# Delta net: output squares on ScalarE, gate product on VectorE, root product on GpSimd, and another order of units within a beat

## What was changed

In the output part, ScalarE reads PSUM bank 6 and writes its squares instead of a copy; VectorE multiplies bank 6 with the gate, then sums the squares; GpSimd multiplies by the root in place of VectorE. Bank 6 is therefore released (`s_o`) by VectorE in step 15 for units 16 to 31, in place of ScalarE in step 14. The buffer `of` is no longer used. For all units, the level-0 joined product on VectorE reads Z from PSUM in place of `Mb` in SBUF, and so waits for TensorE's step 3; the two products for `kqg` on GpSimd become one with a broadcast source. In a beat, VectorE takes step 15 before step 11, and GpSimd takes step 17 first.

```diff
--- before.py
+++ after.py
@@ -264,7 +264,7 @@
         Rb = [A.alloc("Rb%d" % i, [128, 4, 128], BF16) for i in range(2)]
         Yv = [A.alloc("Yv%d" % i, [128, 4, 128], BF16) for i in range(2)]
         Vn = [A.alloc("Vn%d" % i, [128, 4, 128], BF16) for i in range(2)]
-        of = A.alloc("of0", [128, 512], F32)
+        A.alloc("of0", [128, 512], F32)
         og = A.view("gbc", [128, 512], F32)
         oq = A.view("gbc", [128, 512], F32, at=2048)
         oy = [A.alloc("oy%d" % i, [128, 4, 128], BF16) for i in range(2)]
@@ -337,7 +337,7 @@
             sem("e_" + k) for k in ("dp", "dx", "gm", "ep", "ex", "d2", "qk", "m", "kq", "kg", "gi"))
         l_z, l_y, l_v, l_c = sem("l_z"), sem("l_y"), sem("l_v"), sem("l_c")
         s_z, s_p1, s_y, s_p2, s_v, s_p3, s_s, s_po, s_o = (sem("s_" + k) for k in ("z", "p1", "y", "p2", "v", "p3", "s", "po", "o"))
-        o_sq, o_ms, o_ln, o_rs, o_g, o_y, o_t, o_e = (sem("o_" + k) for k in ("sq", "ms", "ln", "rs", "g", "y", "t", "e"))
+        o_sq, o_ms, o_ln, o_rs, o_y, o_t, o_e = (sem("o_" + k) for k in ("sq", "ms", "ln", "rs", "y", "t", "e"))
         ep_mm, ep_sq, ep_rs, ep_rc, ep_st, ep_ad = (sem("ep_" + k) for k in ("mm", "sq", "rs", "rc", "st", "ad"))
         m_o, m_a1, m_s1, m_x1, m_n1, m_h1 = (sem("m_" + k) for k in ("o", "a1", "s1", "x1", "n1", "h1"))
         m_t2, m_tp, m_t3 = ([sem("m_%s%d" % (k, i)) for i in range(2)] for k in ("t2", "tp", "t3"))
@@ -982,9 +982,9 @@
             d_, s_ = n % 2, n // 2
             return d_, s_, (s_ if d_ == 0 else 15 - s_)
 
-        def beats(e, work):
+        def beats(e, work, turn=lambda r: r):
             for g in range(4 * NU + 16):
-                for n in reversed(range(max(0, (g - 19 + 3) // 4), min(NU - 1, g // 4) + 1)):
+                for n in sorted(range(max(0, (g - 19 + 3) // 4), min(NU - 1, g // 4) + 1), key=lambda n: turn(g - 4 * n)):
                     work(e, n, g - 4 * n)
 
 
@@ -1129,7 +1129,6 @@
             act.sem_inc(ph["act"], 1)
             begin(act, "dn")
             act_dn(act)
-            act.wait_ge(o_g, 16)
             act_mid(act)
             for tg in range(2):
                 for i in range(NFI if tg == 0 else 0, NFF):
@@ -1288,8 +1287,8 @@
                 else:
                     m = n - 16
                     if m:
-                        act.wait_ge(o_g, m)
-                    act.copy(out=of, in_=bank(6)).then_inc(s_o, 1)
+                        act.wait_ge(o_ms, m)
+                    act.activation(out=oq, in_=bank(6), func=AF.Square).then_inc(o_sq, 1)
             elif r == 16 and s_ >= 8:
                 m = n - 16
                 act.wait_ge(o_ms, m + 1)
@@ -1490,8 +1489,8 @@
                     dve_product(dve, h, bank(2 * FILL[h][1] + 1))
 
         def dve_dn(dve):
-            beats(dve, dve_unit)
-            dve.wait_ge(o_y, 16)
+            beats(dve, dve_unit, lambda r: 8 if r == 15 else r)
+            dve.wait_ge(o_ms, 16)
             dve.sem_inc(ph["dve"], 1)
 
         def dve_unit(dve, n, r):
@@ -1509,12 +1508,12 @@
                     dve.wait_ge(l_y, upto(LY, n - 2, 3))
                 dve.tensor_tensor(out=Mb[n % 2], in0=gm[:, :, 0, :], in1=heads(D2[n % 2]), op=ALU.mult).then_inc(e_m, 1)
             elif r == 3:
-                dve.wait_ge(e_m, n + 1)
+                dve.wait_ge(l_z, upto(LZ, n, 3))
                 if n >= 2:
                     dve.wait_ge(l_y, upto(LY, n - 2, 4))
                 else:
                     dve.wait_ge(s_z, 4)
-                dve.tensor_tensor(out=joined(Vb[:, 7 * d_, :, :], d_, 0), in0=joined(Mb[n % 2], d_, 0), in1=bc(joined(lmask(d_, 0), d_, 0).unsqueeze(1), [128, 4, 64, 1]), op=ALU.mult).then_inc(l_v, 1)
+                dve.tensor_tensor(out=joined(Vb[:, 7 * d_, :, :], d_, 0), in0=joined(heads(bz(n)), d_, 0), in1=bc(joined(lmask(d_, 0), d_, 0).unsqueeze(1), [128, 4, 64, 1]), op=ALU.mult).then_inc(l_v, 1)
             elif 4 <= r <= 9:
                 k = r - 3
                 dve.wait_ge(l_z, upto(LZ, n, r))
@@ -1532,16 +1531,11 @@
             elif r == 15 and s_ >= 8:
                 m = n - 16
                 dve.wait_ge(o_sq, m + 1)
-                if m >= 4:
-                    dve.wait_ge(o_y, m - 3)
+                if m:
+                    dve.wait_ge(o_y, m)
+                dve.tensor_tensor(out=og, in0=bank(6), in1=gate_s[:, t, :], op=ALU.mult).then_inc(s_o, 1)
                 dve.tensor_reduce(out=small[:, 4 * (m % 4):4 * (m % 4) + 4], in_=heads(oq), axis=AX.X, op=ALU.add).then_inc(o_ms, 1)
-            elif r == 17 and s_ >= 8:
-                m = n - 16
-                dve.wait_ge(o_rs, m + 1)
-                dve.wait_ge(o_g, m + 1)
-                if m >= 2:
-                    dve.wait_ge(o_t, m - 1)
-                dve.tensor_tensor(out=oy[m % 2], in0=heads(og), in1=bc(small[:, 4 * (m % 4):4 * (m % 4) + 4].unsqueeze(2), [128, 4, 128]), op=ALU.mult).then_inc(o_y, 1)
+
 
 
         def gpsimd_program(pool):
@@ -1598,8 +1592,8 @@
             begin(pool, "dn")
             for q in range(2):
                 pool.dma_start(out=wo_at[q * 64:(q + 1) * 64], in_=w_out[q * 256:(q + 1) * 256, :].rearrange("(j d) n -> d j n", d=64)).then_inc(d_wo, 16)
-            beats(pool, pool_unit)
-            pool.wait_ge(o_g, 16)
+            beats(pool, pool_unit, lambda r: 0 if r == 17 else r)
+            pool.wait_ge(o_y, 16)
             pool.sem_inc(ph["pool"], 1)
             wdv = w_dn.rearrange("(c p) n -> p c n", p=128)
             for g in range(MB):
@@ -1665,9 +1659,7 @@
                 pool.wait_ge(e_ex, n + 1)
                 if n >= 3:
                     pool.wait_ge(s_po, n - 2)
-                for a_ in range(2):
-                    ins = pool.tensor_tensor(out=kqg[n % 3][:, :, a_, :], in0=kqT[:, :, t, a_, :], in1=heads(eg[n % 2]), op=ALU.mult)
-                ins.then_inc(e_kq, 1)
+                pool.tensor_tensor(out=kqg[n % 3], in0=kqT[:, :, t, :, :], in1=bc(heads(eg[n % 2]).unsqueeze(2), [128, 4, 2, 128]), op=ALU.mult).then_inc(e_kq, 1)
             elif n == NU - 1 and r == 6:
 
                 pool.wait_ge(e_gm, NU)
@@ -1679,15 +1671,14 @@
                     pool.wait_ge(s_p3, n - 1)
                 pool.tensor_tensor(out=kgb[n % 2], in0=ktok[:, t, :, :], in1=bc(kgs[:, 4 * d_:4 * d_ + 4, t:t + 1], [128, 4, 128]), op=ALU.mult).then_inc(e_kg, 1)
                 pool.tensor_tensor(out=gib[n % 2], in0=bc(identb.unsqueeze(1), [128, 4, 128]), in1=bc(gl[:, 4 * d_:4 * d_ + 4, t:t + 1], [128, 4, 128]), op=ALU.mult).then_inc(e_gi, 1)
-            elif r == 15 and s_ >= 8:
+            elif r == 17 and s_ >= 8:
                 m = n - 16
+                pool.wait_ge(o_rs, m + 1)
                 pool.wait_ge(s_o, n + 1)
-                if m:
-                    pool.wait_ge(o_ms, m)
-                pool.tensor_tensor(out=oq, in0=of, in1=of, op=ALU.mult).then_inc(o_sq, 1)
-                if m:
-                    pool.wait_ge(o_y, m)
-                pool.tensor_tensor(out=og, in0=of, in1=gate_s[:, t, :], op=ALU.mult).then_inc(o_g, 1)
+                if m >= 2:
+                    pool.wait_ge(o_t, m - 1)
+                pool.tensor_tensor(out=oy[m % 2], in0=heads(og), in1=bc(small[:, 4 * (m % 4):4 * (m % 4) + 4].unsqueeze(2), [128, 4, 128]), op=ALU.mult).then_inc(o_y, 1)
+
 
 
         def sync_program(sp):
```

## What the kernel has to compute

```python
def _gated_deltanet(qkv, gate, a, bt, conv_w, a_log, dt_bias, g_out):
    ...
    o_fwd = _gated_delta_chunked(q, k, v, g[0], beta[0])
    flip = lambda t: jnp.flip(t, axis=2)
    o_bwd = flip(_gated_delta_chunked(flip(q), flip(k), flip(v), flip(g[1]), flip(beta[1])))
    o = (o_fwd + o_bwd).transpose(0, 2, 1, 3)
    o = o * lax.rsqrt(jnp.mean(o * o, axis=-1, keepdims=True) + EPS) * g_out.astype(jnp.float32)
    o = o * jax.nn.silu(gate.astype(jnp.float32).reshape(b, s, DN_HEADS, DN_HEAD_V))
    return o.reshape(b, s, DN_WIDTH)
```

## Where the time went without the edit

| what | value |
|---|---|
| time, median of 3 runs | 1254.28 us (1253.43 to 1256.15) |
| profiled execution, its own time | 1256.71 us |
| its span, slowest of 8 cores | 1255.2 us (1245.5 to 1255.2) |
| PE busy over the span | 1147.7 us (91%) |
| DVE (VectorE) busy | 634.8 us (51%) |
| ACT (ScalarE) busy | 615.6 us (49%) |
| POOL (GpSimd) busy | 485.9 us (39%) |

### Profiler output for the unedited kernel

One profiled execution on the slowest core, in us unless ns is written; L12 is line 12 of the kernel. 1 busy time (PEld: TensorE's weight loads), 2 busy tenths in 40 slices (PEclk: granted clock), 3 DMA queues, 4 the chain that ended last, 5 costly groups with the idle time before them and its releaser, 6 DMA issues.

```text
span 1255.2 us, 23954 instructions; the slowest of 8 cores (1245.5 to 1255.2 us)
## 1 busy us (share of the span) xinstructions
PE 1147.7 (91%) x7959; PEld 618.1 (49%) x7959; DVE 634.8 (51%) x1041; ACT 615.6 (49%) x1267; POOL 485.9 (39%) x416
## 2 busy tenths in 40 slices
PE   2688899999799998886789999999999999999997
PEld 1344445454477776764334444434444444444443
DVE  4676565567488888883557997522121111212111
ACT  3465436666389998884557777741111111111111
POOL 0332325442488889995324554221101220000022
PEclk9899999999799999997899999999999999999999
DMA  7987162431200000007945967777742124442011
GB/s 175 171 153 137 22 116 49 83 69 50 51 3 3 2 3 2 3 2 135 231 78 116 172 111 103 118 133 119 120 84 63 51 67 80 72 84 52 17 51 68
DMA packets 103570, 101.00 MB, mean 80 GB/s; under 512 B 72312, under 2 KB 83844, under 8 KB 103452
## 3 DMA queue, kind: packets, MB, share of 16 engines
q0 software_dynamic: 22896, 45.13, 22.9%
q1 hardware_dynamic: 80556, 54.34, 18.5%
HBM read 112.91 MB, written 8.59 MB: 97 GB/s over the span
## 4 chain that ended last, share of the span: by engine, by line
PE 72%; DMA 7%; POOL 6%; ACT 5%; issue 5%; DVE 4%; SPq 0%; ACTq 0%; DVEq 0%; POOLq 0%
PE pb L732 21%; PE pb L750 11%; PE pb L891 7%; DMA arena<-arena 6%; PE pb L765 4%; PE pb L781 4%; PE pb L799 3%; PE pb L840 3%; PE pb L1054 2%; PE pb L952 2%; PE pb L967 2%; POOL arena L1669 2%; PE pb L1058 2%; DMA arena<-x 1%; POOL arena L1681 1%
## 5 line engine op out<-in xcount | busy, mean ns | idle before, releaser
L732 PE MATMUL pb<-arena 128*128 128x512 bf16 x1216 | 262.8, 379 | 2.4 <-DVE arena L1415 2.4
L732 PEld LDWEIGHTS pb<-arena 128*128 128x128 bf16 x1216 | 118.9, 98 | 146.2 <-issue 2.9
L1415 DVE TENSOR_TENSOR arena<-pb,arena 128x512 bf16<-128x512 f32 x88 | 57.2, 687 | 219.5 <-ACT arena L1157 219.3
L1157 ACT ACTIVATE arena<-pb 128x512 bf16<-128x512 f32 x88 | 48.3, 594 | 218.1 <-PE pb L732 216.7
L750 PE MATMUL pb<-arena 128*128 128x512 bf16 x660 | 142.8, 379 | 0.0
L1272 ACT CAST arena<-pb 128x512 bf16<-128x512 f32 x224 | 124.6, 603 | 17.5 <-PE pb L1058 13.1
L1655 POOL DMA_DIRECT2D arena<-w_gu x40 | 21.5, 537 | 255.3 <-PE pb L732 196.6
L1054 PE MATMUL pb<-arena 128*128 128x128 bf16 x896 | 87.9, 221 | 22.6 <-DVE arena L1521 17.7
L750 PEld LDWEIGHTS pb<-arena 128*128 128x128 bf16 x660 | 64.6, 98 | 77.9
L687 POOL TENSOR_TENSOR arena<-arena 128x1024 f32<-128x1024 f32 (+1 forms) x16 | 36.4, 2275 | 150.7 <-DVE arena L654 144.2
L1521 DVE TENSOR_TENSOR arena<-pb,arena 128x256 bf16<-128x256 f32 x192 | 78.7, 420 | 26.0 <-PE pb L1054 23.8
(11 more groups left out here) (224 smaller groups left out, 2265.4 us busy)
## 6 DMA issues: line engine op xcount, KB each, us to landing
arena<-w_gu POOLq DMA_DIRECT2D x44, 512.0 KB, 6.2
arena<-x SPq DMA_DIRECT2D x32, 512.0 KB, 6.2
out<-arena SPq DMA_DIRECT2D x15, 512.0 KB, 2.6
arena<-arena SPq DMA_DIRECT2D x24, 256.4 KB, 3.8
arena<-w_dn POOLq DMA_DIRECT2D x11, 512.0 KB, 8.4
arena<-w_inr POOLq DMA_DIRECT2D x4, 1024.0 KB, 14.4
arena<-w_ckv POOLq DMA_DIRECT2D x4, 1024.0 KB, 11.4
arena<-w_cqt POOLq DMA_DIRECT2D x1, 2048.0 KB, 30.3
```

What stands on the lines that cost most here:

```text
L732: ins = pe.matmul(out=bank(B + 2 * a_ + nn), lhsT=w_[:, c, a_, :], rhs=h3T[:, c, CS[tg * 2 + nn]], start=c == 0, stop=c == 7)
L1415: dve.tensor_tensor(out=aT[(h // 2) % NFF][:, CS[h % 2]], in0=src, in1=sg[h % 2], op=ALU.mult).then_inc(f_at, 1)
```

## Expected

GpSimd was taken as the second half's only bound, ScalarE next at 7.5 us a unit. Gains of 0.7 us over about 15 units, 10.5 us, plus 0 to 1 us in the first half, gave 1243.5 us, range 1239 to 1250.

## On the chip

About level: a run takes 0.39% more time than it did.

| | before | after |
|---|---|---|
| time, median of 6 runs | 1254.76 us | 1260.82 us |
| ratio after / before | | 1.0039 (95%: 1.0025 to 1.0053) |
| profiled span, slowest core | 1255.2 us | 1256.5 us |
| GpSimd busy over the span | 485.9 us | 452.4 us |

The change made the kernel slower by 0.4%, about 4.9 us.

The account below looks back on a forecast made before the run.

Parts of the forecast that it names:

- GpSimd is the bound and nothing else is: Delta net's second half: GpSimd, busy 19.84 of 20 us, alone sets the pace, one unit every 8.27 us.
- ScalarE binds next, at its density of the first half (92%), so 7.5 us a unit: Second half after the change: ScalarE's 7.0 us of work per unit, at 92% busy, makes a unit of 7.5 us.
- GpSimd's sum falls from 8.2 to 7.0 us: Second-half unit: GpSimd loses square and gate product, gains root product, 1.05 us less; merged kqg sheds some 0.2 us.
- The guess that VectorE's root product stretches GpSimd's work by 0.2 us: GpSimd's kqg products: shed 0.2 us or so of stretch seemingly caused by VectorE's root product, both sources in SBUF.
- VectorE ends near 6.7 us a unit, with the gate product read from PSUM at about 0.7 us: Second-half unit on VectorE: loses the 1.34 us root product, gains a PSUM product of about 0.7 us.
- The strongest way to a slower kernel: VectorE's 1.4 us ahead of Yv and longer hold of bank 6: 8.6 us a unit, about 1260 us; slower 0.04.
- About 15 units gain, and what follows moves with the last units: Second half: 0.7 us a unit over about 15 units, 10.5 us; what follows the delta net moves with its end.
- The first half gains 0 to 1 us: Delta net's first half: level 0's joined product waits for TensorE but is shorter, gaining 0 to 1 us.

## Review

### Why the prediction was wrong

The prediction was 1243.5 us, 11 us faster, with 90% on faster; the kernel became 0.4% slower, 4.9 us. Two steps failed. "GpSimd is the bound and nothing else is" promised a gain that a second loop, 0.1 us under the first, did not allow. And the release of a PSUM bank by VectorE, which the prediction saw, was given a chance of 4% and no place in the sum.

**The main cause of the outcome** is the release of PSUM bank 6. Steps 0 and 5 of younger units write this bank, and the change lets VectorE free it, behind its level products, instead of ScalarE. TensorE then waits for it in each of the last twelve units, 0.41 us in all but the first of these, and a late unit starts every 8.67 us instead of every 8.25. With ScalarE releasing the bank again and VectorE's product reading the squares in SBUF, all else as changed, the spacing was 8.27 us and the ratio to before 1.0006 (0.9995 to 1.0018), against 1.0039 as changed. With the product moved behind Yv (the subtraction that feeds the state), so that the bank was freed later, the wait grew to 1.61 us and the ratio to 1.0183.

**GpSimd is the bound and nothing else is.** That GpSimd bound was right: it was busy 19.84 of 20 us and the chain ran through it. That nothing else bound is the step that failed for the gain. With GpSimd's square and gate product cut to one head of four ("GpSimd light" below) and every wait left in place, a late unit went from 8.25 to 8.14 us only, and the time did not move measurably (1.0006, 0.9976 to 1.0037). A second loop stood 0.1 us under the first. Its waits, 0.59 us of TensorE for ScalarE's Y copy and 0.26 us for another copy of ScalarE, stand in most late units of the changed kernel as well, beside the 0.41 us for the bank. The Trainium skill, page "Perfetto Trace Analysis", section "Identifying the Most-Contended Engine", has the engine of highest occupancy optimized first. By that rule GpSimd was the right choice here (99% of the stretch). The trace agrees that it was the bound and shows how little that says of the gain.

**ScalarE binds next, at its density of the first half (92%), so 7.5 us a unit.** This took a sum of busy time for the bound. The loop at 8.1 us passes ScalarE only for part of the turn: Vn copy, the two operations of the root, exponential and Y copy, in order; then TensorE's levels and output; then ScalarE's copy of the transposed output, and TensorE again. (Vn is what the recurrence adds to the state, Y one of the two matrices of each level.) ScalarE was busy 86% of the time there and still held TensorE up for 0.59 us and 0.26 us a unit. With the root's two operations left out as well, the unit fell by 0.41 us to 7.73 us and the ratio to 0.9934 (0.9917 to 0.9951). In the first half there is no root and no second output copy in the queue, so its density could not be carried over.

**GpSimd's sum falls from 8.2 to 7.0 us.** It fell further: 1.16 + 2.14 + 1.04 + 1.05 + 1.05 = 6.4 us. The merged kqg product took 2.14 us where the two took 2.80 and 2.6 was set, the root product 1.04 us where 1.15 was set, and one of the two products of step 10 took 1.05 us where it had taken 1.23. The guess that VectorE's root product stretches GpSimd's work by 0.2 us agrees: with the merged product put into the kernel before, it took 2.14 us in the first half, which has no root product, and 2.36 us in the second, which has VectorE's. The Trainium skill, page "SBUF — State Buffer", section "Summary: rules for kernel authors", says that of a VectorE operation with two SBUF inputs and a GpSimd operation that reads SBUF, the second to issue blocks until the first is done. The trace agrees in direction, with these 0.22 us and with VectorE's side: its root product took 1.34 us before and 0.77 us with GpSimd light. No run here takes the root product away by itself.

**VectorE ends near 6.7 us a unit, with the gate product read from PSUM at about 0.7 us.** Both were right: 0.68 us, and 6.7 us a unit (15.49 of 20 us busy at 8.67 us a unit). What the sum left out is that this product had become the release of a bank.

**The strongest way to a slower kernel** named both the right and a wrong mechanism: product and sum ahead of Yv, and bank 6 held longer, at 8.6 us a unit. The unit's 8.67 us was met. Yv's place was not the cost: with Yv still behind product and sum but the bank released by ScalarE, a unit took 8.27 us, and putting Yv ahead gave 10.36 us. The bank was. Its price, 1260 us, was close to what came; the chance of 4% for it was the error, and it went with the belief that every other loop had 0.7 us of room.

**About 15 units gain, and what follows moves with the last units.** Fifteen were too many: units 16 to 20 still start 6.6 to 7.0 us apart in the kernel before, and only the last eleven spacings are at the late pitch. At 0.7 us each they could have given 7.7 us and not 10.5. The next stage waits for two things, the last units' own work and transfers that are issued once the last unit's kqg product is done. Before, the work came last, and the transfers had landed only 1 us earlier. After the change the last transpose came as early as before (+263.8 for +264.4 us from the first unit's start), but the next stage began 3.5 us later, behind `w_out` (10.7 us) and the row of transfers after it (14.7 us for the last). With ScalarE releasing the bank the last transpose came 4.3 us earlier than before, and neither the next stage (+267.4 for +267.6) nor the time moved. So what counts is the time at which the last unit's kqg product is done; a shorter tail behind it was worth nothing here once the transfers came last.

**The first half gains 0 to 1 us.** It gained nothing: 6.6 us a unit in both, although the level-0 product fell from 0.51 to 0.45 us there.

What stays open: the two small parts (merged kqg, level 0 from Z) put into the kernel before gave 1.0019 (1.0007 to 1.0031), with units of 8.1 and some of 8.9 us. In a long one VectorE's sum waits 0.84 us for GpSimd's square, and TensorE 0.76 us for the level product behind the sum; which of the two parts brings this about was not tried. Nor is it shown what the 1.4 us come from by which the rest of the kernel behind the delta net grew in the profiled run.

### What to carry to other kernels

An engine at 99% with the chain through it says where the bound is, not how far away the next one is; before moving work off it, follow one turn of the loop through the other in-order queues and look for the wait that would take over. When an operation that reads a shared PSUM bank moves to another engine, the release of the bank moves too: count what stands ahead of it in the new queue, as you would count the operation's own time. And look for what starts the next stage's transfers, since a shorter tail behind that point gave nothing here.

### What the runs showed that was not expected

- Two ScalarE operations on four columns, 0.23 and 0.20 us, made each late unit 0.41 us shorter (8.14 to 7.73 us, GpSimd light in both) when they were left out. Moving them one step later instead made the unit 0.53 us longer.
- The place of one 0.68 us operation in VectorE's beat moved the unit between 8.45 us (first), 8.67 us (behind two level products) and 10.36 us (behind Yv).
- One product of 1,024 columns with a broadcast source took 2.14 us on GpSimd; as two of 512 columns it took 2.80 us, beside another VectorE load. In the kernel before, with only this and level 0 changed, it took 2.36 us in the late units.
